# A gating MLP on one Trainium2 core: conditioning groups of two tiles moved into the u products

### What does this kernel compute?

```python
def _chunk_mlp(h, w_in, v_g, w_s, b_s, w_out):
    z = jax.nn.gelu(h @ w_in, approximate=False)
    u, v = jnp.split(z, 2, axis=-1)
    v = _rms_norm(v, v_g).reshape(B, L // CHUNK, CHUNK, A_GROUPS, A_GROUP_DIM)
    s = jnp.einsum('gpq,bnqgc->bnpgc', w_s, v) + b_s.T[:, :, None]
    return (u * s.reshape(B, L, A_WIDTH)) @ w_out
```

### What was edited?

The group of two tiles moves into the u product, behind its fourth of eight input tiles, and DVE reads the groups after the hidden tile's lo part and no more ahead of the spatial bias. Group b stays where it is. In the last turn, which has no second u product, group c stays behind group b.

```diff
+    def u_job(self):
+        ps = self.open()
+        self.unit_ready()
+        self.mixer_in_steps(ps, range(0, 4))
+        self.ada_group(2)
+        self.close(self.mixer_in_steps(ps, range(4, DT)))
+        self.U.step()
...
     def mixer_turn(self, i, last):
         k = self.k
         self.mix(i, 0)
-        self.ada_group(2)
-        self.in_job()
+        self.u_job()
         self.mix(i, 1)
         self.ada_group(1)
-        self.ada_group(2)
-        if not last:
-            self.in_job()
+        if last:
+            self.ada_group(2)
+        else:
+            self.u_job()
             self.ada_group(1)
...
-    def mixed(self, i, m, last, *ada):
+    def mixed(self, i, m, last):
 
         k, v = self.k, self.nc.vector
         self.J.step()
-        for tile, n in ada:
-            self.ada(tile, n)
         self.eng.wait_ge(k.freed[self.J.odd(-1)], self.J.half(-1) + 1)
...
     def mixer_turn(self, i, last):
         k, J = self.k, self.J
-        self.mixed(i, 0, False, (ADA + 6 * i, 2))
+        self.mixed(i, 0, False)
+        self.ada(ADA + 6 * i, 2)
         self.ada_sums(self.k.tmp[:, 3:4, 0:UNIT], 1)
         self.ada_sums(self.k.adu, 2)
         J.step()
         self.split()
-        self.mixed(i, 1, last, (ADA + 6 * i + 2, 1), (ADA + 6 * i + 3, 2))
+        self.mixed(i, 1, last)
+        self.ada(ADA + 6 * i + 2, 1)
+        self.ada(ADA + 6 * i + 3, 2)
         self.ada_sums(self.k.tmp[:, 3:4, 0:UNIT], 1)
```

### Where does the old version spend its time?

How to read it: one execution, slowest core, us unless ns; L and a number is a source line. 1 busy time by engine, 2 the same in 40 slices (tenths; PEclk the granted TensorE clock), 3 DMA queues, 4 the chain that set the end, 5 groups by cost and what they waited for, 6 DMA issues and landing times.

```text
span 3379.1 us, 47629 instructions
## 1 busy us (share of the span) xinstructions
PE 3199.7 (95%) x18673; PEld 3098.3 (92%) x18673; DVE 1763.4 (52%) x3018; ACT 947.1 (28%) x1364; POOL 197.7 (6%) x233
## 2 busy tenths in 40 slices
PE   6999999997999999999899799989879999999997
PEld 4999999996999999999799788878779999999996
DVE  8765878878433333333636566665673333333333
ACT  4433111114211111111332555464641111111114
POOL 2100000003000000000211100000030000000002
PEclk8999999999999999999999899999989999999998
DMA  6444332330111111111113110101001111111111
GB/s 220 131 147 156 119 107 89 112 108 26 44 41 41 43 43 43 41 40 44 32 35 127 52 31 18 34 17 38 13 13 44 44 43 43 40 41 43 43 39 61
DMA packets 271962, 206.85 MB, mean 61 GB/s; under 512 B 15150, under 2 KB 243804, under 8 KB 271852
## 3 DMA queue, kind: packets, MB, share of 16 engines
q1 hardware_dynamic: 260908, 163.50, 15.9%
q0 software_dynamic: 10944, 41.85, 3.6%
HBM read 183.92 MB, written 21.40 MB: 61 GB/s over the span
## 4 chain that ended last, share of the span: by engine, by line
PE 80%; DVE 12%; issue 3%; ACT 3%; DMA 1%; SPq 0%; POOL 0%; DVEq 0%; ACTq 0%; POOLq 0%
PE set L575 65%; PE set L1066 4%; PE set L1054 3%; PE turned L797 2%; DVE pa L2169 2%; PE set L697 1%; PE set L631 1%; DVE tmp L1986 1%; DVE soft L2642 1%; DVE hlo L1995 1%; DVE x L1963 1%; ACT pr L1198 1%; PE set L1039 1%; DVE rstd L1972 1%; DVE pah L2110 1%
## 5 line engine op out<-in xcount | busy, mean ns | idle before, releaser
L575 PE MATMUL set<-hhi,whi 128*128 128x384 f32 x2856 | 659.3, 338 | 2.1 <-ACT tmp L1198 2.1
L575 PE MATMUL set<-hhi,wlo 128*128 128x384 f32 x2856 | 654.5, 337 | 0.0
L575 PE MATMUL set<-hlo,whi 128*128 128x384 f32 x2856 | 654.3, 337 | 0.0
L2187 DVE SCALAR_TENSOR_TENSOR x<-set,mod,x 128x128 f32<-128x128 f32 x720 | 400.0, 611 | 267.1 <-PE set L575 266.7
L575 PEld LDWEIGHTS set<-hhi,wlo 128*128 128x128 f32 x2856 | 514.7, 190 | 0.0
L575 PEld LDWEIGHTS set<-hhi,whi 128*128 128x128 f32 x2856 | 512.3, 190 | 2.4 <-ACT tmp L1198 2.4
L575 PEld LDWEIGHTS set<-hlo,whi 128*128 128x128 f32 x2856 | 514.4, 190 | 0.0
L1908 DVE TENSOR_TENSOR wlo<-wraw,whi 128x1024 fp32r<-128x1024 f32 x189 | 230.4, 1220 | 426.3 <-ACT whi L1198 424.4
L1198 ACT ACTIVATE whi<-wraw 128x1024 fp32r<-128x1024 f32 (+1 forms) x203 | 210.0, 1036 | 652.8 <-PE set L575 650.1
L575 PE MATMUL set<-ghi,whi 128*128 128x384 f32 x1296 | 294.8, 335 | 1.9 <-DVE x L2187 1.9
L575 PE MATMUL set<-glo,whi 128*128 128x384 f32 x1296 | 294.1, 334 | 0.0
(11 more groups left out here) (226 smaller groups left out, 4104.3 us busy)
## 6 DMA issues: line engine op xcount, KB each, us to landing
wraw<-in_f_w_in SPq DMA_DIRECT2D x176, 256.0 KB, 3.0
adu<-in_ada_w SPq DMA_DIRECT2D x48, 512.0 KB, 6.1
wraw<-in_f_w_out SPq DMA_DIRECT2D x88, 256.0 KB, 3.1
wraw<-in_a_w_in SPq DMA_DIRECT2D x64, 256.0 KB, 3.1
v_scratch<-vst POOLq DMA_DIRECT2D x16, 576.0 KB, 3.0
vld<-v_scratch POOLq DMA_DIRECT2D x16, 576.0 KB, 4.4
aldr<-in_ada_w SPq DMA_DIRECT2D x8, 1024.0 KB, 11.1
adv<-in_ada_w SPq DMA_DIRECT2D x16, 512.0 KB, 4.3
```

What stands on the lines that cost most here:

```text
L575: last = nc.tensor.matmul(ps[:, b, 0:cols], w, m[:, b * cols:(b + 1) * cols], start=(i == 0 and p == 0), stop=(i == n - 1 and p == 2))
L2187: last = v.scalar_tensor_tensor(dst, src, k.mod[:, gate + n, c:c + 1], dst, ALU.mult, ALU.add)
```

### How long did it take before?

| what | value |
|---|---|
| median of three runs | 3374.39 us |
| the profiled execution's own time | 3380.61 us |
| its span (first to last instruction) | 3379.1 us |
| busy share of the span: PE / weight loads / DVE / ACT / POOL | 95% / 92% / 52% / 28% / 6% |
| mean granted TensorE clock (1.00 is 2.4 GHz) | 0.973 |
| the eight turns | 326 to 784 us of the span |
| chain that ended last: PE / DVE / issue / ACT / DMA | 80% / 12% / 3% / 3% / 1% |

### What did the forecast say?

DVE's chain to the first output tile, which frees job 0's set, was to bound the turns. Turns 1 to 6 -2.2, turn 0 -2.4, turn 7 +0.5, falls +3.2 sum to -0.9 us: 3374.39 becomes 3373.5, range 3364 to 3383.

### Did it help?

Change in run time: +0.25%.

The changed kernel takes 3382.12 us (median of 20 executions, 3376.23 to 3390.83) against 3372.89 of the kernel before (20 executions beside them, 3369.62 to 3380.09): ratio 1.0025, 95% interval 1.0019 to 1.0032. That is slower by 8.4 us (6.4 to 10.8). The forecast was no change, 3373.5; the time lies inside the range and at the price of the clock rival (3382.9), though not all of that rival's reasons hold. The profiled execution took 3380.03, only 0.6 less than the profiled one of before.

The account below looks back on a forecast made before the run.

Parts of the forecast that it names:

- the clock rival: PE's clock falls behind the wait for job 0's set in every turn: +8.5 us, 3382.9; chance 0.20.
- Group a inside u1: On DVE, the read waits for group a in the middle of the first u product; sums start 0.7 us later.
- the wait for the set: PE waits about 2.2 us ahead of output job 2 until DVE frees job 0's PSUM set.
- A turn without a fall: Middle turns 1 to 6 without a drop of PE's clock behind the new wait: 59.87 us each.
- Turn 0: PE's wait of 4.21 us goes, the split comes sooner, and job 2 moves earlier: -2.4 us.
- moving the sum onto the median: The profiled execution is 6.2 us over the median, so -0.9 is applied to 3374.39, giving 3373.5 us.
- the two long ones come down: Turns 2 and 3, 61.28 us each, come down to 59.87: 2 x -1.41 = -2.8 us.
- the falls: PE's clock drops behind the new wait for job 0's set in two of six turns, 1.6 us each: +3.2.
- The early landing: Rival: raw weights for DVE's sums land sooner, its 1.43 us wait vanishes: -12.5 us, 3362; chance 0.11.
- TensorE didn't set the pace: Rival that TensorE paces the turns, each keeping the 3.1 us PE is early: about -27 us, 3348; chance 0.04.
- another regime: From first spatial product to job 0's freed set, DVE is nearly full (36.06 of 38.20 us), unlike the TensorE-bound whole.

Follow-up runs that it names:

- the fill: Changed kernel plus twelve unread matmuls per turn ahead of output job 2, where PE would wait for job 0's set: 3378.70 us, ratio 1.0008 to before.
- early_w: Changed kernel with the conditioning weights of one tile issued ahead of the weight unit that waits for the split: 3366.31 us, ratio 0.9969 to before.

### Why was the prediction wrong?

**Right, by its own steps.** Much of the mechanism came as the steps had it, here in turn 3 of the first profile:

- Group a inside u1 was to make the sums 0.7 late; they are 0.66 late. The split was to be 0.7 late and the bias 0.35: the split starts at 530.58 - 512.82 = 17.76 against 17.10 and the bias (at 531.72) at 18.90 against 18.59, so 0.66 and 0.31.
- Group c waits no more, and the wait for the set is 1.89, near the 2.2 forecast.
- A turn without a fall was to be 59.87 at a landing of 6.85; the rule gives 59.90. A fall was taken at 1.6 and costs 1.6.
- Turn 0 was to give 2.4 back and gives 2.5 in the means (65.1 to 62.6), though not at the place named: PE waits 3.0 to 4.1 us there for group d and some 0.3 for the set, not 2.2.

By the sum the changed kernel's profiled time is 3380.61 - 0.9 = 3379.7, and the four profiled executions have 3380.2 in the mean. This is partly luck: turns 1 to 6 are 3.0 longer than the sum has them, turn 7 to the end 0.4 longer, turn 0 is 1.2 shorter and starts 1.9 earlier.

**The step that failed first: moving the sum onto the median.** The prediction took 6.2 us off, the first profile's excess over the median of three runs, as if the changed kernel had it too. Most of the excess was chance: the seven profiled executions of the kernel before average 3376.0, 4.6 less than the first, and the changed kernel's four average 1.9 less than its median of 20, not 6.2 more. Part of it was also counted twice: the -2.8 of "the two long ones come down" is itself part of that profile's excess (8 of the 42 turns in the seven profiles are that long). An excess that the change removes can't also be taken off afterwards.

**The term that was mis-sized: the falls.** The prediction took two of six at 1.6, +3.2; 14 of 24 are 3.5 of six, +5.6. The Trainium skill, "TensorE: Matmul & The Clock Gate", section "A second HAM failure mode: psum-queue depth-cycling", tells of a kernel whose clock swings because PE idles briefly and often between groups of matmuls. Taken as a rule for each of these waits, all six would fall: the trace agrees for 14 waits of 24.

**The terms together.** For turns 1 to 6 the prediction had 361.4 - 2.2 + 3.2 = 362.4, so +1.0. The means give 365.4 - 359.6 = +5.8. Of the 4.8 between, 1.8 are the baseline (361.4 against 359.6), 2.4 the falls, and some 0.6 the landing (6.93 against 6.85) and small differences. Turn 0 gives 2.5 back, turn 7 to the end costs 1.7 (predicted 0.5; before alone scatters by 6.6 there), and turn 0 starts 0.9 earlier: +4.2 in the profiles. The timed runs have 8.4 (6.4 to 10.8). So the terms named account for some 5 of the 9 us by which the forecast missed. The 2 to 7 us between the profiles and the timed runs are within the scatter of seven and four executions: those of before average 3.1 over its median of 20, those of the changed kernel 1.9 under. No profile shows where these lie: this stays open.

**The rivals.** The clock rival's time was met, its account only in part: the fill took some 0.17% of 0.25% back, but without falls the change gained nothing, where that rival began from -4.1. The early landing didn't come by itself (6.93 against the 6.85 that was taken). TensorE didn't set the pace until DVE's chain was some 7 us shorter (6.1 of sums and 1.3 of the wait for the weights). The Trainium skill, "Perfetto Trace Analysis", section "Identifying the Most-Contended Engine", has the engine of the highest occupancy optimized first. That would have misled here: PE's wait for group c was taken away, and what ended last was DVE. Nor does the window of the earlier trace rows show another regime by its busy times, as the prediction has it, for in that stretch too PE is fuller (36.85 us) than DVE (36.06). Which wait ends last showed it, not which engine is fullest.

### What carries over to other kernels?

A wait taken off the fullest engine is worth only the slack of the chain beside it: 0.6 us here, while the wait moved to the next set. Shorten that chain in the same change, or expect nothing; the same moved groups cost 0.25% alone and gained 0.54% with it. Ask also what runs beside a clock fall: ahead of the point where two chains meet it is partly hidden (0.5 of 1.6 us here), behind it nothing hides it. And take a profile's excess over the median as chance until several profiles show otherwise: neither carry it over to the changed kernel nor book its parts as a gain.

### What did the runs show of the hardware?

- Behind one and the same wait, 1.86 to 1.89 us for a set, the granted clock fell in 14 of 24 turns of the changed kernel. Behind the 1.2 us of early_w it fell in none of six, while behind 1.34 us for group c, among small groups, it fell in 35 of 42 turns of the kernel before (all six of the first profile). The length of a wait alone doesn't tell.
- The same loads, at the same place in the queue, landed 6.23 to 7.69 us after the issue in the changed kernel's 24 turns (5.99 to 7.95 in the 42 of before). Where a landing is a link of the longest chain, it shows in the turn one for one.
- The timed runs of early_w lie in two groups, 3359.0 to 3360.8 and 3366.3 to 3367.6, with nothing between; the profile is of the first. Why was not found.
